# The first two projection quads of layer 1 on unscaled x, and a tile-by-tile end of the setup

## The chip, the cores and the metric

The kernel runs on one core of one Trainium2 chip. The metric is the device time of one execution in microseconds; the median of three runs before the change is 2118.67 us (2116.68 to 2120.09).

## The reference, cut to what matters

A two-layer decoder trunk takes one step for a prompt (256 rows) and eight samples of four rows each, so T = 288 rows of D = 2048. Layer 0 mixes GLA and mLSTM heads, layer 1 is a Mamba-2 mixer; both begin with an RMS norm and an input projection. Everything is float32.

```python
def _rms(x):
    return x * lax.rsqrt(jnp.mean(jnp.square(x), axis=-1, keepdims=True) + EPS)
def rmsnorm(x, w):
    return (_rms(x.astype(F32)) * w.astype(F32)).astype(x.dtype)

def c_mixer(h, s_ssm, s_conv, w_in, conv_w, conv_b, dt_bias, ...):   # layer 1
    proj = h @ w_in
    z, xbc, dt = _split(proj, (D_INNER, SSD_CONV_DIM, SSD_HEADS))
    xbc, conv_new = causal_conv(xbc, s_conv, conv_w, conv_b)
    xbc = jax.nn.silu(xbc.astype(F32))
    dt = jax.nn.softplus(dt + dt_bias)
    ...
# trunk: x = x + ab_mixer(rmsnorm(x, norm_ab), ...); x = x + c_mixer(rmsnorm(x, norm_c), ...)
```

The factor 1/rms is one number per row, so a projection of x * w that leaves it out can be multiplied by it afterwards, column by column of the transposed product.

## The kernel before, in words

x is kept transposed: `xT` is 16 tiles (k) of 128 features by 288 rows. A float32 product is made of three matmuls on rounded halves (hi and lo): w_hi*x_hi, w_hi*x_lo, w_lo*x_hi (lines 147 to 149). The weights come in *quads* of 256 columns, a quad in four *units* of four k tiles (512 KB). A unit is loaded by SP (`load_unit`), ScalarE rounds it to `w_hi` (`split_hi_unit`, line 128), VectorE makes `w_lo` (`split_lo_unit`, line 134), and TensorE runs 24 matmuls on it (`project_unit`). There are four raw slots and four split slots; the counters `split` and `used` order everything, and each engine's order is written out by hand.

`setup` transposes x, then runs quads 0 and 1 of layer 0 on x * w without 1/rms (`raw_high`, `raw_low`, lines 301 to 309), while the sum of squares and its root are made. The scaled x then takes the place of the raw x in `xn_hi` and `xn_lo`, in chunks of four tiles: ScalarE waits until TensorE has used a unit of quad 1, copies the chunk (line 513) and splits a unit of quad 2; VectorE makes the low half (line 426) and splits that unit. The block ends, and `ab_mixers` starts. Between two blocks all engines meet.

At the end of layer 0, `OutRest` runs the second half of the output projection in eight groups (`t_group`, two tiles of x each; in a loop on TensorE, ScalarE and VectorE), adds it to x (`v_group`), and sums the squares. Then come the total (line 242), the root (lines 165 to 173), the scaling of 16 tiles (line 267), the high and low halves (lines 252 and 281), and the product of the 64 gate columns (`gate_product`, 48 matmuls). Then the block ends and `ssd_mixer` starts. Its first group runs five quads: 0 and 1 are the x columns of the convolution, 2 its B and C columns, 3 and 4 are z. Beside them `Gates1` turns the gates into decay columns (48 + 11 small transposes on TensorE), VectorE runs the convolution in four taps (`v_prep` 12 to 15), ScalarE a tanh, VectorE the SiLU (`v_prep` 17), and TensorE's scan of the group begins with transposes of that result (line 2215). GpSimd loads the scan's states, `negc` and `we` once the gates are done (lines 2144, 2149, 2134).

Of the kernel before, what the change touches and what calls it, by code (L numbers as in the profile page):

```python
# [30 lines left out]
P = 128  # L31
# [75 lines left out]
def weight_sems(sem, tag):  # L107

    return dict(arrived=[sem(f"{tag}_w_arrived{j}") for j in range(RAW)], hi=sem(f"{tag}_w_hi"),
                split=sem(f"{tag}_w_split"), used=sem(f"{tag}_w_used"), turns=sem(f"{tag}_w_turns"))  # L110
# [6 lines left out]
def load_unit(sp, core, ws, quad, j, src):  # L117

    sp.wait_ge(ws["split"], quad * UNITS + (j + 1))
    sp.sem_inc(ws["turns"], 1)  # L120
    sp.dma_start(core.w_raw[:, j % RAW], src).then_inc(ws["arrived"][j % RAW], 16)

# [15 lines left out]
def project_unit(pe, core, ws, quad, j, hi, lo, kt0, banks, first, last):  # L138

    pe.wait_ge(ws["split"], quad * UNITS + (j + 1 + RAW))  # L140
    for m in range(2):
        for kk in range(UK):
            k = kt0 + UK * j + kk
            col = slice(P * m, P * m + P)
            f = first and j == 0 and kk == 0
            e = last and j == UNITS - 1 and kk == UK - 1
            pe.matmul(banks[m][:, 0:T], core.w_hi[:, j, kk, col], hi[:, k], start=f, stop=False)  # L147
            pe.matmul(banks[m][:, 0:T], core.w_hi[:, j, kk, col], lo[:, k], start=False, stop=False)  # L148
            ins = pe.matmul(banks[m][:, 0:T], core.w_lo[:, j, kk, col], hi[:, k], start=False, stop=e)  # L149
    ins.then_inc(ws["used"], 1)  # L150

# [163 lines left out]
def setup(nc, core, io, scr, ws, gw, first, r):  # L315

    with ExitStack() as tmp:
# [13 lines left out]
                 "gate_w_in gate_w_hi gate_w_lo product").split()  # L331
# [25 lines left out]
        @block.sync  # L357
        def _(sp):
            for q in range(4):
                c = slice(q * D // 4, (q + 1) * D // 4)  # L360
                sp.dma_start(xr[:, 0:2, c], io["x_prompt"][0].rearrange("(j p) c -> p j c", p=P)[:, :, c]).then_inc(x_in[q], 16)
                sp.dma_start(xr[0:TS, 2, c], io["x_sample"].rearrange("b t c -> (b t) c")[:, c]).then_inc(x_in[q], 16)
                sp.dma_start(core.w_raw[:, q], wq[:, UK * q:UK * q + UK, 0:GW]).then_inc(ws["arrived"][q], 16)
            for j in range(UNITS):
                wait_turned(sp, j)
                sp.dma_start(scr["x0T"][:, chunk(j)], xT[:, chunk(j)]).then_inc(stored[j], 16)
                load_unit(sp, core, ws, 1, j, wq[:, UK * j:UK * j + UK, 1024:1024 + GW])
            for src, slot, row in plan[5:]:
                sp.dma_start(par[row:row + src.shape[0], slot], src).then_inc(e["par_in_late"], 16)
            for quad in range(2, RAWQ + 2):  # L370
                for j in range(UNITS):
                    c0 = 2048 + (quad - 2) * GW if quad < 4 else 4096
                    load_unit(sp, core, ws, quad, j, wq[:, UK * j:UK * j + UK, c0:c0 + GW])
# [47 lines left out]
        def _(dve):  # L421
# [49 lines left out]
            for c in range(UNITS):  # L471
                swap_low(c)
            dve.wait_ge(e["normed"], UNITS)

        @block.scalar
        def _(act):
# [33 lines left out]
            for c in range(UNITS):  # L510
# [8 lines left out]
            act.wait_ge(ws["used"], 3 * UNITS)  # L519
            for m in range(2):  # L520
                ins = act.activation(first[:, 2 + m], pairs[1][m][:, 0:T], ACT.Copy)
            ins.then_inc(e["first_out"], 1)

        @block.tensor
        def _(pe):
# [47 lines left out]
            unit(1, 3)  # L573
# [172 lines left out]
def ab_mixers(nc, core, io, out, scr, g, ws):  # L746

    with ExitStack() as tmp:
# [88 lines left out]
        def _(sp):  # L837
            g0.sync(sp)
            load_head(sp, 0, 0, 0, first=4)
# [392 lines left out]
        def _(act):  # L1232
            st = Steps(act, s["act"])
            act.sem_inc(s["proj_free"], 4)  # L1234
# [255 lines left out]
        def _(dve):  # L1490
# [4 lines left out]
            for ml, h, q0, sml, sh, H in turns(dve):  # L1495
# [4 lines left out]
                if sml is None:  # L1500
                    g0.vector(dve, None, st, gb)
                for i in range(2 if sml is None else 0, 8 if ml or sml else 6):
                    for j in range(UNITS):
                        if ml is not None:
                            split_lo_unit(dve, core, ws, q0 + i + 1, j)
                        if sml is None:
                            g0.vector(dve, (i, j), st, gb)
# [116 lines left out]

class OutRest:
# [5 lines left out]
    def __init__(self, nc, core, sem, io, out, scr, op, gw, xT, sq, var, r, t1, rows):  # L1631
# [5 lines left out]
        self.saved = [sem(f"rest_saved{i}") for i in range(self.RS)]  # L1637
        self.x_in, self.dve_s, self.act_s, self.turned = (sem("rest_" + n) for n in "x_in dve act turned".split())
        self.y_rows = [sem("rest_y_rows_vector"), sem("rest_y_rows_scalar")]
        self.gw_in, self.gw_hi, self.gw_lo, self.prod = (sem("rest_" + n) for n in "gate_w_in gate_w_hi gate_w_lo product".split())  # L1640
        self.wh, self.wl = (x[:].rearrange("p k t -> p (k t)")[:, 0:KT * 64].rearrange("p (k c) -> p k c", c=64)
# [3 lines left out]
    def sync(self, sp):  # L1645
# [47 lines left out]
    def tensor(self, pe):  # L1693
# [70 lines left out]
    def scalar(self, act):  # L1764
# [15 lines left out]
        for og in range(2):  # L1780
            split_hi(act, core, ws, q0 + og + 1)
            self.a_squares(act, None, 2 * og)
        with act.Fori(1, OG // 2 - 1) as pr:
            for par in range(2):
                split_hi(act, core, ws, pr * 2 + (q0 + par + 1))
                self.a_squares(act, (None, 2 * par), pr * 4 + 2 * par)
        for og in (OG - 2, OG - 1):
            split_hi(act, core, ws, q0 + og + 1)
            self.a_squares(act, None, 2 * og)
# [3 lines left out]
        norm.scalar_r(act, st)  # L1793
# [14 lines left out]
    def vector(self, dve):  # L1808
        core, ws, q0, norm = self.core, self.op.ws, self.q0, self.norm
        st = Steps(dve, self.dve_s)  # L1810
        for og in range(2):
# [11 lines left out]
        for og in (OG - 2, OG - 1):  # L1823
            if not (self.last and og == OG - 1):
# [4 lines left out]
        if self.last:  # L1829
            norm.vector_columns(dve, core.bank[4], st)  # L1830
            dve.wait_ge(norm.root, 1)
            for n in range(0, 12, 2):
                self.rows_out(dve, lambda o, i, r: dve.tensor_scalar(o, i, r, None, ALU.mult), n)
            return

        def gate_low():
            dve.wait_ge(self.gw_hi, 1)
            dve.tensor_tensor(self.wl, self.gw[:], self.wh.bitcast(F32), ALU.subtract).then_inc(self.gw_lo, 1)

        norm.vector(dve, core.bank[4], st, gate_low)  # L1840
        dve.wait_ge(norm.done, KT // 4)
# [20 lines left out]
class Gates1:  # L1862
# [60 lines left out]
    def vector(self, dve, k, st):  # L1923
# [4 lines left out]
        if k is None:  # L1928
            dve.memset(pad[:], 0.0)
            st.then_wait(dve.tensor_copy(keep2[:], core.keep[0:64]))  # L1930
            dve.memset(keep2[:, P:P + 1], 0.0)
            dve.wait_ge(self.s_in, 32)
            dve.tensor_scalar(dt[:], B[4][0:64, 0:T], par[:, 0:1], None, ALU.add).then_inc(self.u_d, 1)
# [36 lines left out]
def ssd_mixer(nc, core, io, out, scr, g, ws):  # L1970
# [6 lines left out]
    with ExitStack() as tmp:  # L1977
# [33 lines left out]
        b_arrived = [sem(f"b_arrived{j}") for j in range(RAW)]  # L2011
# [52 lines left out]
        TAIL_STEPS = (14, 16)  # L2064

# [12 lines left out]
        def load_group(sp, gg):  # L2078
            for i in range(SL):
                if isinstance(gg, int) and gg == 0 and i == 0:  # L2080
                    continue
                for j in range(UNITS):
                    k = slice(UK * j, UK * j + UK)
                    quad = gg * SL + (Q_SSD + i)
                    if i == 2:
                        srcs = [wv[:, k, bass.ds(gg * P + (8192 + 1024 * t), P)] for t in range(2)]
                        sp.wait_ge(ws["split"], quad * UNITS + (j + 1))
                        sp.sem_inc(ws["turns"], 1)
                        for t, arrived in ((0, b_arrived[j % RAW]), (1, ws["arrived"][j % RAW])):
                            sp.dma_start(core.w_raw[:, j % RAW, :, t * P:(t + 1) * P], srcs[t]).then_inc(arrived, 16)  # L2090
# [257 lines left out]
        def _(pe):  # L2348
            for gg, G in turns(pe, True):
# [3 lines left out]
                for i in range(SL):  # L2353
                    if gg is not None:

                        n = gg * SL + (i - 1)
                        if i > 1 or (i == 1 and G is not None):
                            pe.wait_ge(s["proj_free"], n)
                    for j in range(UNITS):
# [5 lines left out]
                        if gg is not None:  # L2365
                            project_unit(pe, core, ws, gg * SL + (Q_SSD + i), j, core.xn_hi, core.xn_lo, 0, pairs[i % 2], True, True)
                            if G is None:
                                g1.tensor(pe, 4 * i + j)
# [10 lines left out]
        def a_evac(act, gg, i):  # L2379
            act.wait_ge(ws["used"], gg * (SL * UNITS) + (Q_SSD + i + 2) * UNITS)  # L2380
            if i == 0:
                act.wait_ge(s["conv_in_used"], gg + 1)
            if i == 3:
# [85 lines left out]
        def _(act):  # L2469
            st = Steps(act, s["act"])  # L2470
            for gg, G in turns(act):
# [4 lines left out]
                for i in range(SL):  # L2476
                    for j in range(UNITS):
                        if G is not None and i == 0 and j == 0:
                            a_step(act, 0, G, st)
                        if gg is not None:  # L2480
                            if i == 1:
                                act.wait_ge(b_arrived[j % RAW], gg * (16 * UNITS // RAW) + 16 * (j // RAW + 1))
                            split_hi_unit(act, core, ws, gg * SL + (Q_SSD + i + 1), j)
                            if G is None:
                                g1.scalar(act, 4 * i + j, st)
# [186 lines left out]
        def _(dve):  # L2672
            st = Steps(dve, s["dve"])
            dve.memset(cwide[:], 0.0)
            st.then_wait(dve.memset(xp[:, :, 0:3], 0.0))
            dve.sem_inc(s["conv_in_used"], 1)
            for gg, G in turns(dve):
                st.restart()
# [3 lines left out]
                if G is None:  # L2682
                    g1.vector(dve, None, st)
                for i in range(SL):
                    for j in range(UNITS):
                        if G is not None and i == 0 and j == 0:
                            v_step(dve, 0, G, st)
                        if gg is not None:
                            split_lo_unit(dve, core, ws, gg * SL + (Q_SSD + i + 1), j)
                        if G is None:  # L2690
                            g1.vector(dve, 4 * i + j, st)
                            if 4 * i + j == 6:
# [6 lines left out]
                        if gg is not None:  # L2699
                            v_prep(dve, 4 * i + j, gg, st)  # L2700
# [52 lines left out]
```

## Time and profile before

| | us |
|---|---|
| median of three runs | 2118.67 |
| the profiled execution | 2118.82 |
| its span, first to last instruction | 2117.0 |
| TensorE busy | 2019.5 (95%) |
| VectorE busy | 1424.5 (67%) |
| ScalarE busy | 1014.4 (48%) |

The busy time of an engine is the union of its instructions. Matmuls are pipelined: one of 128x288 lasts 0.30 us in the records, while the next starts 0.13 us later. A number in square brackets at the end of a timeline row is the idle time of the engine before that instruction, with what ended it. PEclk is the granted clock of TensorE, 1.00 being 2.4 GHz and 0.50 being 1.2 GHz.

### The profile page before, as it was taken

The page shows a single profiled execution, that of the slowest core. Times are in us where ns is not written, and L with a number is a line of the kernel's source. Part 1 is how long each engine was busy: PE and PEld are TensorE (multiplying, and loading weights), DVE is VectorE, ACT ScalarE, POOL GpSimd, SP SyncE. Part 2 cuts the span into 40 slices and gives each one's busy share as a digit, 9 for nine tenths or more (in the row PEclk, how much of TensorE's full clock was granted, in tenths as well). Part 3 has the DMA queues.
Part 4 walks back from the last instruction along what each step waited for, and adds up shares of the span by engine and source line. Part 5 has one row for each costly group of instructions (what it writes and reads, how often), then busy time and mean ns, then how long its engine had stood idle before and what let it go on. Part 6 is the DMA issues. An engine that isn't in the chain of part 4 may idle for free. (4 is left out here: it accounts for less than half of the span.)

```text
span 2117.0 us, 41371 instructions
## 1 busy us (share of the span) xinstructions
PE 2019.5 (95%) x15166; PEld 1900.8 (90%) x15166; DVE 1424.5 (67%) x2646; ACT 1014.4 (48%) x1554; POOL 327.4 (15%) x570
## 2 busy tenths in 40 slices
PE   8899999999999999989998799999999999999997
PEld 7899889898999999989998799898988988989997
DVE  6675665748557494766655567878888888885543
ACT  6544443444443343443334336557466574564444
POOL 2010212212102021130100021131221312201000
PEclk9999999999999999999999899999999999999998
DMA  7484858667749476585965476575665766766852
GB/s 217 122 269 143 293 178 269 208 230 230 229 140 308 126 249 216 163 318 187 323 223 171 114 205 189 173 215 179 209 201 179 214 190 203 212 216 206 281 182 85
DMA packets 339301, 437.41 MB, mean 207 GB/s; under 512 B 19592, under 2 KB 298936, under 8 KB 337692
## 3 DMA queue, kind: packets, MB, share of 16 engines
q1 hardware_dynamic: 298700, 297.85, 46.4%
q0 software_dynamic: 40224, 137.30, 19.0%
q8 instruction: 117, 1.92, 0.4%
q14 instruction: 36, 0.29, 0.0%
q10 hardware_dynamic: 224, 0.05, 0.0%
HBM read 355.05 MB, written 80.06 MB: 206 GB/s over the span
## 5 line engine op out<-in xcount | busy, mean ns | idle before, releaser
L147 PE MATMUL bank<-xn_hi,w_hi 128*128 128x288 f32 x3584 | 1087.4, 303 | 22.0 <-ACTq L1234 5.5
L148 PE MATMUL bank<-xn_lo,w_hi 128*128 128x288 f32 x3584 | 1063.2, 297 | 0.0
L149 PE MATMUL bank<-xn_hi,w_lo 128*128 128x288 f32 x3584 | 1060.0, 296 | 0.0
L134 DVE TENSOR_TENSOR w_lo<-w_raw,w_hi 128x1024 fp32r<-128x1024 f32 x512 | 622.6, 1224 | 557.7 <-ACT w_hi L128 546.0
L128 ACT ACTIVATE w_hi<-w_raw 128x1024 fp32r<-128x1024 f32 x512 | 539.8, 1059 | 851.4 <-PE bank L149 716.6
L147 PEld LDWEIGHTS bank<-xn_hi,w_hi 128*128 128x128 f32 x3584 | 678.0, 189 | 57.5 <-issue 30.0
L148 PEld LDWEIGHTS bank<-xn_lo,w_hi 128*128 128x128 f32 x3584 | 679.1, 189 | 1.6
L149 PEld LDWEIGHTS bank<-xn_hi,w_lo 128*128 128x128 f32 x3584 | 680.2, 190 | 0.0
L2140 POOL DMA_DIRECT2D out_ssm_s<-ssd_state x64 | 47.9, 756 | 301.3 <-DVE ssd_state L2579 238.6
L1468 DVE SCALAR_TENSOR_TENSOR state<-state,decay,bank 128x512 f32<-128x512 f32 x128 | 87.0, 745 | 0.0
L2413 ACT ACTIVATE ssd_state<-ssd_state,ssd_we 128x128 f32<-128x128 f32 x256 | 82.5, 414 | 0.0
L147 PE MATMUL bank<-oc_o_hi,w_hi 128*128 128x288 f32 x256 | 75.9, 297 | 0.0
L149 PE MATMUL bank<-oc_o_hi,w_lo 128*128 128x288 f32 x256 | 75.9, 297 | 0.0
L148 PE MATMUL bank<-oa_o_lo,w_hi 128*128 128x288 f32 x256 | 75.5, 295 | 0.0
L149 PE MATMUL bank<-oa_o_hi,w_lo 128*128 128x288 f32 x256 | 75.5, 295 | 0.0
L147 PE MATMUL bank<-oa_o_hi,w_hi 128*128 128x288 f32 x256 | 75.1, 293 | 0.0
L148 PE MATMUL bank<-oc_o_lo,w_hi 128*128 128x288 f32 x256 | 74.6, 292 | 0.0
L2518 DVE SCALAR_TENSOR_TENSOR ssd_conv_out<-ssd_conv_in,ssd_conv_w,ssd_conv_out 128x312 f32<-128x312 f32 x144 | 67.5, 539 | 0.0
L2134 POOL DMA_DIRECT2D ssd_state<-in_state_ssm x64 | 47.5, 750 | 83.6 <-DMA out_ssm_s<-ssd_state 77.9
L2564 DVE TENSOR_SCALAR ssd_decay<-ssd_neg_c,ssd_cols_cur 128x128 f32<-128x128 f32 (+1 forms) x256 | 58.7, 272 | 1.9
L895 POOL DMA_DIRECT2D out_mc_s<-state x64 | 35.0, 547 | 129.1 <-DVE state L1468 121.1
L148 PEld LDWEIGHTS bank<-oc_o_lo,w_hi 128*128 128x128 f32 x256 | 48.8, 191 | 0.0
(492 smaller groups left out, 2276.6 us busy)
## 6 DMA issues: line engine op xcount, KB each, us to landing
w_raw<-in_w_in_ab SPq DMA_DIRECT2D x224, 512.0 KB, 4.0
w_raw<-in_w_in_c SPq DMA_DIRECT2D x128, 512.0 KB, 4.4
w_raw<-in_w_out_ab SPq DMA_DIRECT2D x64, 512.0 KB, 4.6
w_raw<-in_w_out_c SPq DMA_DIRECT2D x64, 512.0 KB, 4.5
state<-in_state_gla POOLq DMA_DIRECT2D x64, 256.0 KB, 7.0
out_gla_s<-state POOLq DMA_DIRECT2D x64, 256.0 KB, 5.4
state<-in_state_mlstm_c POOLq DMA_DIRECT2D x64, 256.0 KB, 6.7
out_mc_s<-state POOLq DMA_DIRECT2D x64, 256.0 KB, 4.7
```

Source lines behind the costliest of these rows:

```text
L128: act.activation(core.w_hi[:, j], core.w_raw[:, j % RAW], ACT.Copy).then_inc(ws["hi"], 1)
L134: dve.tensor_tensor(core.w_lo[:, j], core.w_raw[:, j % RAW], core.w_hi[:, j].bitcast(F32), ALU.subtract).then_inc(ws["split"], 1)
L147: pe.matmul(banks[m][:, 0:T], core.w_hi[:, j, kk, col], hi[:, k], start=f, stop=False)
L148: pe.matmul(banks[m][:, 0:T], core.w_hi[:, j, kk, col], lo[:, k], start=False, stop=False)
L149: ins = pe.matmul(banks[m][:, 0:T], core.w_lo[:, j, kk, col], hi[:, k], start=False, stop=e)
L895: pool.dma_start(dst[:, kt], state[:, b, kt]).then_inc(st_out[b][kt], 16)
L1468: dve.scalar_tensor_tensor(state[:, b, kt], state[:, b, kt], dec[:, kt, b:b + 1], B[4 + g][:, :], ALU.mult, ALU.add).then_inc(s["upd_done" ...
L2134: pool.dma_start(state[:, b], ssm_in[b, bass.ds(gg * 512, 512), :].rearrange("(q p) n -> p q n", p=P)).then_inc(st_in[half], 16)
L2140: pool.dma_start(ssm_out[b, bass.ds(gg * 512, 512), :].rearrange("(q p) n -> p q n", p=P), state[:, b]).then_inc(st_out[half], 16)
L2413: ins = act.activation(state[:, b, q], state[:, b, q], ACT.Copy, scale=we[:, q, e:e + 1])
L2518: ins = dve.scalar_tensor_tensor(cy[:, m, 0:CL], xp[:, m, tap:tap + CL], w_, cy[:, m, 0:CL], ALU.mult, ALU.add)
L2564: ins = dve.tensor_scalar(PP[rows, h, c0:c1], nb[rows, h, i0:i0 + c1 - c0], cc[rows, col, h:h + 1], 0.0, ALU.add, ALU.min)
```

## The change

In the setup, the last unit of quad 1 runs tile by tile and the scaled x follows it tile by tile; the last unit of quad 2 is split, and the result of quad 1 copied out of its banks, in the next block. The load of the last unit of quad 3 moves there too.

At the layer change the loops over the output projection's groups are written out. ScalarE and VectorE make the halves of x * w for every tile as soon as it is there (32 instructions). TensorE runs quad 0 of layer 1, with the total after its second unit, the gates' product, and quad 1, all on unscaled x, in this block; the scaled x then takes its place as in the setup. The root is handed to the next block in bank 5. There VectorE multiplies the gates and the banks of quads 0 and 1 by it (8 instructions in place of ScalarE's 8 copies), and the first group begins at quad 2. The gates' transposes follow the units (2,1) and (3,0) instead of (0,3) and (1,1). SP loads quads 0, 1 and 2 before the block ends, and the last store of x stands behind quad 1's loads.

```diff
+def project_last(pe, core, ws, quad, hi, lo, banks, tile_used):
+    j = UNITS - 1
+    pe.wait_ge(ws["split"], quad * UNITS + (j + 1 + RAW))
+    for kk in range(UK):
+        ...
+        for m in range(2):
+            ...                       # the three matmuls of project_unit
+        ins.then_inc(tile_used if kk < UK - 1 else ws["used"], 1)
+def swap_high_last(act, core, ws, quad, xT, tile_used, high):
+    for kk in range(UK):
+        k = KT - UK + kk
+        ...                           # waits for tile_used, the last for used
+        act.activation(core.xn_hi[:, k], xT[:, k], ACT.Copy).then_inc(high, 1)
+def swap_low_last(dve, core, xT, high, normed):
+    for kk in range(UK):
+        ...
+        dve.wait_ge(high, UNITS + kk)
+        dve.tensor_tensor(core.xn_lo[:, k], xT[:, k], core.xn_hi[:, k].bitcast(F32), ALU.subtract).then_inc(normed, 1)
 def setup(...):                       # VectorE
-            for c in range(UNITS):
+            for c in range(UNITS - 1):
                 swap_low(c)
+            swap_low_last(dve, core, xT, e["high"], e["normed"])
                                       # TensorE
-            unit(1, 3)
+            project_last(pe, core, ws, 1, core.xn_hi, core.xn_lo, pairs[1], e["tile_used"])
 def ab_mixers(...):                   # ScalarE
-            act.sem_inc(s["proj_free"], 4)
+            act.sem_inc(s["proj_free"], 3)
+            split_hi_unit(act, core, ws, RAWQ, UNITS - 1)
+            for m in range(2):
+                ins = act.activation(g["front"][:, 2 + m], proj_banks[1][m][:, 0:T], ACT.Copy)
+            ins.then_inc(s["proj_free"], 1)
 class OutRest:                        # sync
+            for i in range(2):
+                for j in range(UNITS):
+                    c0 = 4096 + GW * i
+                    load_unit(sp, self.core, op.ws, Q_SSD + i, j, wc[:, UK * j:UK * j + UK, c0:c0 + GW])
+            norm.store(sp, self.scr["x1T"], 3)
             for j in range(UNITS):
-                load_unit(sp, self.core, op.ws, Q_SSD, j, wc[:, UK * j:UK * j + UK, 4096:4096 + GW])
-            norm.store(sp, self.scr["x1T"], 3)
+                ...
+                load_pair_unit(sp, self.core, op.ws, Q_SSD + 2, j, [wc[:, k, c0:c0 + P] for c0 in (8192, 9216)])
                                       # tensor
-            with pe.Fori(1, OG // 2) as pr:
-                self.t_group(pe, pr * 2, 0)
-                self.t_group(pe, pr * 2 + 1, 1)
-            norm.tensor_total(pe, B[4])
+            for og in range(2, OG):
+                self.t_group(pe, og, og % 2)
+            for j in range(UNITS):
+                self.t_raw(pe, 0, j)
+                if j == 1:
+                    norm.tensor_total(pe, B[5])
             pe.wait_ge(self.gw_lo, 1)
-            gate_product(pe, core, self.wh, self.wl, B[4][0:64, 0:T], norm.done, self.prod)
+            gate_product(pe, core, self.wh, self.wl, B[4][0:64, 0:T], self.raw_lo, self.prod)
+            for j in range(UNITS - 1):
+                self.t_raw(pe, 1, j)
+            project_last(pe, core, self.op.ws, Q_SSD + 1, core.xn_hi, core.xn_lo, raw_banks(core)[1], self.tile_used)
+    def v_first(self, dve, st):       # after the groups
+        ...
+        split_lo_unit(dve, core, ws, quad, 0)         # quad is 1 of layer 1
+        split_lo_unit(dve, core, ws, quad, 1)
+        ...                                           # var, Newton's step
+        dve.tensor_copy(core.bank[5][:, 0:T], norm.r[:])
+        split_lo_unit(dve, core, ws, quad, 2)
+        split_lo_unit(dve, core, ws, quad, 3)
+        for c in range(UNITS):
+            dve.wait_ge(norm.stored[c], 16)
+            ...                                       # 4 tiles scaled
+        for c in range(UNITS - 1):
+            norm.rest(dve, 4 * c)
+            split_lo_unit(dve, core, ws, quad + 1, c)
+        swap_low_last(dve, core, self.xT, norm.high, norm.done)
 def ssd_mixer(...):                   # VectorE, ahead of the first group
+            st.then_wait(dve.tensor_copy(r[:], B[5][:, 0:T]))
+            g1.vector(dve, None, st, r)
+            split_lo_unit(dve, core, ws, Q_SSD + 2, UNITS - 1)
+            for i in range(2):
+                for m in range(2):
+                    bk = raw_banks(core)[i][m]
+                    dve.tensor_tensor(xp[:, 2 * i + m, 3:3 + TP], bk[:, 0:TP], r[:, 0:TP], ALU.mult)
+                    ...                               # the 32 sample rows likewise
+                ins.then_inc(s["proj_free"], 1)
...
-                for i in range(SL):
+                for i in range(2 if G is None else 0, SL):
```

## Rows read from the trace of the kernel before

**Rows 1.** The page: span; busy time by engine; the group of line 128.

```profile
span 2117.0 us, 41371 instructions
...
PE 2019.5 (95%) x15166; PEld 1900.8 (90%) x15166; DVE 1424.5 (67%) x2646; ACT 1014.4 (48%) x1554; POOL 327.4 (15%) x570
...
L128 ACT ACTIVATE w_hi<-w_raw 128x1024 fp32r<-128x1024 f32 x512 | 539.8, 1059 | 851.4 <-PE bank L149 716.6
```

**Rows 2.** Waits of PE, whole span: line, released by, us in total, times, longest.

```profile
PE bank L290 <- DVE xn_lo L281: 10.4, 2, 9.2
...
PE bank L2215 <- DVE ssd_xbc L2531: 3.5, 1, 3.5
...
PE bank L2295 <- DVE ssd_tail L2509: 1.1, 1, 1.1
```

**Rows 3.** Timeline of PE, end of setup: start us, us, instruction, idle before.

```profile
56.84 0.29 PE L149 MATMUL bank<-xn_hi,w_lo 128*128 128x288 f32 x1
...
62.65 0.58 PE L147 MATMUL bank<-xn_hi,w_hi 128*128 128x288 f32 x1 [5.52 <-ACTq L1234]
```

**Rows 4.** Timeline of DVE, end of setup.

```profile
56.59 1.23 DVE L134 TENSOR_TENSOR w_lo<-w_raw,w_hi 128x1024 fp32r<-128x1024 f32 x1
...
59.70 1.22 DVE L134 TENSOR_TENSOR w_lo<-w_raw,w_hi 128x1024 fp32r<-128x1024 f32 x1
```

**Rows 5.** Busy time by stage: PE, PEld, DVE, ACT, POOL, then PEclk, DMA share, GB/s.

```profile
57.10:67.60 10.50, 4.98 (x22) 4.98 (x22) 5.92 (x11) 2.71 (x4) 0.00 (x0) 0.67 0.58 175
...
1060.00:1090.00 30.00, 30.00 (x229) 30.00 (x228) 14.79 (x19) 11.80 (x14) 1.73 (x2) 1.00 0.82 265
...
1158.10:1184.90 26.80, 9.38 (x50) 7.63 (x51) 18.75 (x32) 10.92 (x12) 0.00 (x0) 0.75 0.06 23
...
1184.90:1261.10 76.20, 70.81 (x545) 69.81 (x545) 45.04 (x101) 30.81 (x47) 11.90 (x19) 0.98 0.72 202
...
1262.20:1265.60 3.40, 3.40 (x16) 3.40 (x16) 3.24 (x8) 0.00 (x0) 0.00 (x0) 0.50 0.16 23
...
1218.00:1238.00 20.00, 20.00 (x152) 20.00 (x151) 7.63 (x24) 6.12 (x13) 7.65 (x11) 1.00 0.96 276
```

**Rows 6.** Timeline of PE, layer change.

```profile
1157.77 0.29 PE L149 MATMUL bank<-oa_o_hi,w_lo 128*128 128x288 f32 x1
...
1184.91 0.37 PE L147 MATMUL bank<-xn_hi,w_hi 128*128 128x288 f32 x1 [1.74 <-PEq L2719]
```

**Rows 7.** Timeline of DVE, layer change.

```profile
1164.79 0.46 DVE L256 TENSOR_SCALAR oa_var<-bank 128x288 f32<-128x288 f32 x1 [1.42 <-PE bank L242]
...
1168.99 3.52 DVE L267 SCALAR_TENSOR_TENSOR oa_xT<-oa_xT,parT,oa_r 128x288 f32<-128x288 f32 x8
...
1178.39 2.68 DVE L281 TENSOR_TENSOR xn_lo<-oa_xT,xn_hi 128x1152 fp32r<-128x1152 f32 x2
```

**Rows 8.** Lines 303 and 308 in setup: the raw halves; ns min/median/max, starts.

```profile
L303 ACT ACTIVATE xn_hi<-su_xT,parT x16: 518/520/536, 10.6 to 27.7; 128x288 fp32r<-128x288 f32 x16
...
L308 DVE SCALAR_TENSOR_TENSOR xn_lo<-su_xT,parT,xn_hi x16: 514/515/520, 11.2 to 28.3; 128x288 fp32r<-128x288 f32 x16
```

**Rows 9.** Timeline of DVE and ACT, first group of layer 1.

```profile
1247.94 2.81 DVE L2518 SCALAR_TENSOR_TENSOR ssd_conv_out<-ssd_conv_in,ssd_conv_w,ssd_conv_out 128x312 f32<-128x312 f32 x6
...
1254.76 1.77 ACT L2449 ACTIVATE ssd_conv_tanh<-ssd_conv_out 128x1872 f32<-128x1872 f32 x1 [5.62 <-DVE ssd_conv_out L2518]
...
1258.66 1.75 DVE L2527 SCALAR_TENSOR_TENSOR ssd_xbc<-ssd_conv_tanh,ssd_conv_out 128x1536 f32<-128x1536 f32 x1
```

**Rows 10.** Timeline of POOL, first group of layer 1.

```profile
1217.89 0.58 POOL L2144 DMA_DIRECT2D ssd_neg_c<-scr_negc  x1 [11.28 <-DVE ssd_cols L1967]
```

**Rows 11.** DMA issues, 1185 to 1270 us: engine, count, KB each, median us to landing.

```profile
ssd_state<-in_state_ssm POOLq DMA_DIRECT2D x8, 256.0 KB, 10.8
...
ssd_neg_c<-scr_negc POOLq DMA_DIRECT2D x1, 1152.0 KB, 9.6
...
ssd_we<-scr_we POOLq DMA_DIRECT2D x2, 64.0 KB, 8.7
```

More of the change, by code:

```diff
@@ L109, in weight_sems @@
     return dict(arrived=[sem(f"{tag}_w_arrived{j}") for j in range(RAW)], hi=sem(f"{tag}_w_hi"),
[L110 removed]
+                split=sem(f"{tag}_w_split"), used=sem(f"{tag}_w_used"), turns=sem(f"{tag}_w_turns"),
+                pair=[sem(f"{tag}_w_pair{j}") for j in range(RAW)])
 def load_unit(sp, core, ws, quad, j, src):
@@ L370, in _ @@
             for quad in range(2, RAWQ + 2):
-                for j in range(UNITS):
+                for j in range(UNITS if quad == 2 else UNITS - 1):
                     c0 = 2048 + (quad - 2) * GW if quad < 4 else 4096
@@ L518, in _ @@
                         act.activation(core.parT[:, s * P + c0:s * P + n], B[5 + s % 2][:, (s // 2) * P + c0:(s // 2) * P + n], ACT.Copy)
[L519 to L522, printed above, removed]
+            act.wait_ge(e["scaled"], UNITS)
+            swap_high_last(act, core, ws, RAWQ - 1, xT, e["tile_used"], e["high"])
         @block.tensor
@@ L1636, in __init__ @@
         self.weighed, self.raw = sem("rest_weighed"), sem("rest_raw_rows")
-        self.saved = [sem(f"rest_saved{i}") for i in range(self.RS)]
+        self.saved = [sem(f"rest_saved{i}") for i in range(self.RS)] if self.last else []
         self.x_in, self.dve_s, self.act_s, self.turned = (sem("rest_" + n) for n in "x_in dve act turned".split())
@@ L1779, in scalar @@
             return
-        for og in range(2):
+        for og in range(OG):
             split_hi(act, core, ws, q0 + og + 1)
+            for k in (2 * og, 2 * og + 1):
+                act.wait_ge(norm.ready, k + 1)
+                raw_high(act, core, self.xT, C_NC, k).then_inc(self.raw_hi, 1)
             self.a_squares(act, None, 2 * og)
[L1783 to L1789, printed above, removed]
+        quad = Q_SSD + 1
         act.wait_ge(self.gw_in, 16)
@@ L1792, in scalar @@
         act.activation(self.wh, self.gw[:], ACT.Copy).then_inc(self.gw_hi, 1)
-        norm.scalar_r(act, st)
+        split_hi_unit(act, core, ws, quad, 0)
+        split_hi_unit(act, core, ws, quad, 1)
+        act.wait_ge(norm.var_ok, 1)
+        rsqrt_act(act, norm.r[:], norm.var[:], st).then_inc(norm.r0, 1)
+        split_hi_unit(act, core, ws, quad, 2)
+        split_hi_unit(act, core, ws, quad, 3)
+        for c in range(UNITS - 1):
+            act.wait_ge(norm.scaled, c + 1)
+            act.wait_ge(ws["used"], (quad + 1) * UNITS + c + 1)
+            act.activation(core.xn_hi[:, 4 * c:4 * c + 4], self.xT[:, 4 * c:4 * c + 4], ACT.Copy).then_inc(norm.high, 1)
+            pair_arrived(act, ws, 0, c)
+            split_hi_unit(act, core, ws, quad + 1, c)
+        act.wait_ge(norm.scaled, UNITS)
+        swap_high_last(act, core, ws, quad, self.xT, self.tile_used, norm.high)
     def v_group(self, dve, og, par):
@@ L1823, in vector @@
         for og in (OG - 2, OG - 1):
-            if not (self.last and og == OG - 1):
+            if og < OG - 1:
                 split_lo(dve, core, ws, q0 + og + 1)
@@ L2086, in load_group @@
                         srcs = [wv[:, k, bass.ds(gg * P + (8192 + 1024 * t), P)] for t in range(2)]
[L2087 to L2090, printed above, removed]
+                        load_pair_unit(sp, core, ws, quad, j, srcs)
                     else:
@@ L2475, in _ @@
                     continue
-                for i in range(SL):
+                if G is None:
+                    pair_arrived(act, ws, 0, UNITS - 1)
+                    split_hi_unit(act, core, ws, Q_SSD + 2, UNITS - 1)
+                    g1.scalar(act, 0, st)
+                for i in range(2 if G is None else 0, SL):
                     for j in range(UNITS):
```

135 lines of the change are left out of this document (103 added, 32 removed).

## The prediction

> **What bounds the kernel now.** The page comes first [rows 1]: TensorE is busy for 2019.5 of 2117.0 us, so at most 97.5 us of idle time can be won, and a change pays only where TensorE waits, or where its clock is low. The list of its waits is next [rows 2]: the longest one by far, 10.4 us in two pieces, is that of the gates' product for the low half of the scaled x (line 281), at the layer change. The list also names the two waits in the first group of layer 1 that matter below: 3.5 us for the convolution's result and 1.1 us for its tails. Then the timelines of the two places. At the setup's end TensorE ends at 56.84 + 0.29 = 57.1 and goes on at 62.65 [rows 3]. At the layer change it ends at 1158.1 and reaches quad 0 of layer 1 at 1184.9 [rows 6]. Last the stages as sums [rows 5]: of the 26.8 us of the layer change it is busy for 9.4, at a granted clock of 0.75; after the setup's end the clock is 0.67 over 10.5 us; in the 76.2 us of the first group TensorE is busy for 70.8. In a stage that is full, 229 matmuls start in 30.0 us [rows 5], one each 0.131 us, so a unit of 24 takes 3.14 us.
>
> **The setup's end.** What ends last there is VectorE: its split of quad 2's last unit ends at 59.70 + 1.22 = 60.9 [rows 4], and TensorE starts 1.7 us after that [rows 3]; this is the price of the block change. With the change this split is gone from the setup, and the low half of the last chunk comes in four tiles. VectorE is free for them at 56.59 + 1.23 = 57.8 [rows 4]. Eight operations of that shape took 3.52 us [rows 7], 0.44 each, so four end at 57.8 + 1.8 = 59.6. ScalarE isn't later: its copy of the last tile, at most 0.52 us [rows 8] after TensorE's end at 57.1, is done by 57.8. The block ends 1.3 us sooner. The bounds are 0 (each tile waits for its own release and the four take as long as the chunk and the split did) and 2.7 us (VectorE follows ScalarE at once and ends at 58.2). In four pieces the low half costs 1.8 us instead of 1.34 [rows 7]; this is in the sum.
> What is put off is hidden: the split of the unit, 1.06 us on ScalarE [rows 1] and 1.2 on VectorE, and two copies. They stand first on ScalarE and behind the gates' few operations on VectorE in the next block, and TensorE needs them after three units, 9.4 us. Quad 3's last load now waits on SP behind six small loads and that split; TensorE reaches its unit seven units, 22 us, into the block. If that cover were gone, each us late would be a us lost.
> The clock of 0.67 over 10.5 us [rows 5] is half speed for 6.9 us, in which TensorE worked nearly all of its 5.0 us; that costs 2.5 us. The idle time falls from 5.5 to 4.2 us only. I count nothing back; the bounds are 0 and 2.5.
>
> **The layer change.** From 1158.1 TensorE now has work at once: eight units (25.1 us), 48 matmuls of the gates (6.3), and the total (0.5, an estimate from two float32 matmuls of 288 columns). That is 31.9 us, to 1190.0. Is it fed? The raw halves cost ScalarE 16 times 0.52 and VectorE 16 times 0.515 us [rows 8], one us each per group of four units. In a stage of 30 us VectorE is busy for 14.8 and ScalarE for 11.8 [rows 5], so it hides. The last two tiles wait for the last group's sum at 1158.1: two additions, two raw halves on either engine, a split and two sums, some 4 us. TensorE wants them with its fourth unit at 1168: 6 us to spare. The root took 4.2 us from variance to scaling [rows 7]; now it stands behind the total at 1164.4, the gates' weights and two splits, at about 1171. Two splits (2.5) and 16 scalings at 0.44 (7.0) end at 1180.6, and the first chunk is scaled at about 1175. TensorE releases the first chunk of raw x only at 1180.6, behind quad 0, the gates and one unit. So the root, which bounded this stage, is hidden.
> The last store of x stands behind quad 1's loads on SP, the last of which waits for quad 0's last split at 1161; VectorE's scaling of the last chunk, which waits for that store, comes at 1179.
> The tail is as in the setup. TensorE releases chunk 2 at 1186.9; ScalarE copies it (about VectorE's 1.34) and splits a unit (1.06); VectorE makes the low half from 1188.2 (1.34), splits the unit (1.23), and makes four tiles (1.8): 1192.5. With the block change of 1.7 the next block starts at 1194.2. TensorE idles for 4.2 us here, in place of 20.
>
> **The first group.** Before, it took 76.2 us from 1184.9 to the transposes that wait for the convolution [rows 2, 5]; TensorE was busy for 70.8. Eight units less are 45.7 us. To this come the clock and the last wait. After an idle time like this one I count one piece at half speed, as at 1262.2, 3.4 us at 0.50 [rows 5]: 1.7 us lost (bounds 0 and 3.4). For the last wait, take both chains from the end of quad 3's first unit. TensorE has seven units and some transposes, 22 + 2.4 us. VectorE has five splits (6.2), four taps at no more than 2.8 (11.2), the tanh between (1.8), the last product (1.8) [rows 9], the decay columns and small ones, 23 to 26 us. They end level, and I take a wait of 1.5 us; the bounds are 0 and the 4.6 of before [rows 2]. The gates, formerly beside quads 0 and 1, now have to fit beside quad 2 with 8 products from the banks (2.6 us by 0.44 and less each); before, VectorE was busy for 45.0 of 76.2 us with all of it [rows 5]. The stage takes 45.7 + 1.7 + 1.5 = 48.9 us, to 1243.1, and gains 1261.1 - 1243.1 = 18.0 us.
> After it, 3.4 us at half clock followed the wait of 3.5 us [rows 5]. A wait of 1.5 us should spare that: 1.7 us (bounds 0 and 1.7). From there TensorE bounds every group, and the lead is kept to the end.
>
> **The sum.** 1.3 + 18.0 + 1.7 = 21.0 us. The profiled execution took 2118.82 us, 1.8 more than its span, and stands 0.15 above the median of the runs; 2118.67 - 21.0 = 2097.7 us.
>
> **Rivals.** *The loads crowd the shorter group.* GpSimd's loads of decay rows, `we` and states, 3.3 MB [rows 11], start when the gates are done: at 1217.9 before [rows 10], 43 us ahead of 1261.1, and by the order of the code about 30 us into the new block, only 19 us ahead. In the 20 us from 1218 the DMA engines were busy at 0.96 [rows 5], and weights share them. For it: the waits of 1.1 and 3.5 us [rows 2] came behind that stretch. Against: the weights of quads 2 and 3 are all in by then. If those waits come back and the clock drops again, 4.6 - 1.5 + 1.7 = 4.8 us are lost: 2102.5 us.
> The Trainium skill, DMA: Bandwidth & Descriptors, section "Issuing engines are not separate DMA queues", says that transfers issued by different engines run on the same 16 DMA engines and interleave. By that rule GpSimd's transfers slow SP's even though they have a queue of their own; no run here shows it for the new order.
> *The clock doesn't fall.* If TensorE keeps its full clock over both block changes, 2.5 and 1.7 us come back: 2093.5 us. Against: 5.5 us of idle cost it in the setup.
> *It doesn't fill.* If the raw halves or the splits of quad 0 come late, so that TensorE still waits for the root, only the setup's part remains: 2117.4 us. Against: the 6 us to spare.
> *Slower: the scan's first loads decide.* `we` is read with the convolution's last product, some 14 us after its issue in the new order; it landed after 8.7 us, the states after 10.8 [rows 11]. Each us beyond 14 is lost, as VectorE stands still and TensorE behind it. Where the landing takes more than 14 + 21 = 35 us the gain is gone; at 40 us the time is 2123. Only a queue four times as slow as here would do it.
>
> **How the numbers follow.** Forecast 0.62, crowding 0.16, the clock 0.12, not filled 0.05, slower 0.05. The forecast's own range is 2095 to 2101. With the first two rivals and the bounds of waits and clock, 2091 to 2106 us should hold the time 8 times in 10. About 0.2%, 4.2 us, is what a measurement of this kernel can tell: faster 0.91, the same 0.04, slower 0.05.
>
> **What would show it.** In the profile after: TensorE's two waits for lines 281 and 242 gone; one gap of about 4 us at the layer change, 32 us after 1157; the transposes of line 2215's kind about 18 us sooner, with a wait of 0 to 3 us; the setup's gap at 4.2 us. The prediction is wrong where the gap stays at 10 us or more, or where the first group takes over 54 us from its start to those transposes.

## The result and the profile after

The changed kernel took 2106.32 us (median; 2105.04 to 2109.23, 4 runs) beside 2119.38 us of the kernel before on the same chip: ratio 0.994, 95% interval 0.9924 to 0.9955. It is faster, as forecast, but by 13.1 us where 21.0 were predicted, and it stands just above the range. Three later timings of the same kernel, made as the measure for the experiments, had medians of 2099.45, 2101.84 and 2103.94 us (ratios 0.990, 0.9905, 0.9925), while the kernel before stayed at 2119.0 to 2120.7. The mean of all 19 runs is 2102.9 us, that of the 41 runs before 2119.6: a gain of 16.7 us. Some 4 us of the forecast are truly missing by this mean. The mean of the first timing lies 4.8 us above that of the 15 later runs, more than the scatter of runs within a timing (2.5 us) explains; no run shows why.

The page of the changed kernel answers to [rows 1]: TensorE is as busy as before, only the idle time is less.

```profile
span 2107.8 us, 41336 instructions
...
PE 2021.7 (96%) x15166; PEld 1904.5 (90%) x15166; DVE 1432.7 (68%) x2679; ACT 1019.8 (48%) x1568; POOL 327.4 (16%) x570
```

Its waits of TensorE from 1150 to 1262 us answer to [rows 2]. The wait for the low half (10.4 us) and the one for the total (line 242, 5.4 us) are gone, that for the convolution fell from 3.5 to 1.4, and there is a new one, for z; the gap of the block change, 4.0 us, is the other that is left:

```profile
PE bank L161 <- ACT ssd_z L2524: 4.1, 1, 4.1
...
PE bank L2344 <- DVE ssd_xbc L2668: 1.4, 1, 1.4
```

TensorE's timeline at the two places and behind them (start us, us, instruction, idle before) answers to [rows 3, 6]: the setup's gap, the gap at the layer change, the transposes of x that end the first group, and the first matmul behind them.

```profile
61.19 0.37 PE L161 MATMUL bank<-xn_hi,w_hi 128*128 128x288 f32 x1 [3.54 <-ACTq L1282]
...
1197.01 0.58 PE L161 MATMUL bank<-xn_hi,w_hi 128*128 128x288 f32 x1 [3.97 <-PEq L2872]
...
1245.65 1.09 PE L2344 MATMUL bank<-ident,ssd_xbc 128*128 128x128 f32 x8 [1.35 <-DVE ssd_xbc L2668]
...
1250.82 0.61 PE L161 MATMUL bank<-xn_hi,w_hi 128*128 128x288 f32 x1 [4.08 <-ACT ssd_z L2524]
```

Its stages as sums answer to [rows 5] (stretch, length; busy of PE, PEld, DVE, ACT, POOL; granted clock, DMA share, GB/s): the layer change from the end of the out projection at 1160.7, the first group, and the 11 us behind it. The layer change is full up to its gap (32.3 of 36.3 us) and the first group is full (47.3 of 48.7). Behind it TensorE stands for 4.1 us and then works at 1.2 GHz: 34 matmuls in 11.35 us, the transposes among them.

```profile
1160.70:1197.00 36.30, 32.34 (x242) 32.02 (x242) 28.38 (x46) 18.93 (x24) 0.00 (x0) 0.98 0.37 110
1197.00:1245.65 48.65, 47.29 (x353) 46.56 (x353) 38.82 (x104) 20.04 (x28) 11.91 (x19) 0.91 0.72 208
1245.65:1257.00 11.35, 7.27 (x34) 7.04 (x35) 6.62 (x18) 2.76 (x5) 0.00 (x0) 0.70 0.73 221
```

What z waited for is on ScalarE's timeline. Its copies of z out of the banks of quad 4 (line 2524) stand behind the splits of the last two units of the next quad, and these waited 4.61 and 1.39 us for their weights.

```profile
1246.66 1.06 ACT L142 ACTIVATE w_hi<-w_raw 128x1024 fp32r<-128x1024 f32 x1 [4.61 <-DMA w_raw<-in_w_in_c]
1249.11 1.06 ACT L142 ACTIVATE w_hi<-w_raw 128x1024 fp32r<-128x1024 f32 x1 [1.39 <-DMA w_raw<-in_w_in_c]
1250.07 0.69 ACT L2524 ACTIVATE ssd_z<-bank 128x288 f32<-128x288 f32 x2
```

GpSimd's first loads, which stood 43 us ahead of the transposes [rows 10], now stand 17 us ahead of them, right beside these two weight units:

```profile
1228.36 0.58 POOL L2273 DMA_DIRECT2D ssd_neg_c<-scr_negc  x1 [15.91 <-DVE ssd_cols L2099]
...
1230.19 5.93 POOL L2263 DMA_DIRECT2D ssd_state<-in_state_ssm  x8
```

The kernel before had the same crowding, which the rows ahead of the prediction do not show. Four weight units that SP issued beside GpSimd's loads, from 1219.8 to 1229.4 us, landed after 11.6 to 15.1 us (median 14.0), the one issued at 1216.6 after 3.8. ScalarE waited 6.46 us for one of them, and copies out of banks (line 2388, at 1235.4) stood behind that split. TensorE worked without a break meanwhile [rows 5, 1218 to 1238]: it wasn't in need of these banks yet.

```profile
w_raw<-in_w_in_c SPq DMA_DIRECT2D x4, 512.0 KB, 14.0
...
1234.47 1.06 ACT L128 ACTIVATE w_hi<-w_raw 128x1024 fp32r<-128x1024 f32 x1 [6.46 <-DMA w_raw<-in_w_in_c]
```

All profiles side by side, worked out from the traces (us): from the start to ScalarE's first split of quad 3; to the end of layer 0's out projection; to the first transpose of x in the first group; to the first split of quad 78, the second quad of the second group; to that of quad 112; to the end.

```
                 setup  layer 0  change+1st group  behind it  groups    end    span
before           68.36  1089.71       103.01          5.84    588.45  261.63  2116.99
after            66.24  1094.45        84.96         11.30    588.62  262.18  2107.75
after_again      65.83  1092.21        82.54          9.69    588.70  263.52  2102.50
after_third      66.56  1090.66        85.22         11.53    588.81  262.05  2104.83
after_fourth     65.31  1091.93        82.61         11.96    588.69  262.14  2102.64
setup_only       65.33  1092.71       105.25          4.31    588.56  261.56  2117.72
layer_only       68.17  1091.98        84.15         11.37    588.71  261.67  2106.05
evac_first       65.22  1096.42        85.16          5.05    587.95  262.03  2101.84
early_states     65.19  1092.71        85.22          4.59    588.74  262.05  2098.49
late_states      66.62  1094.55        85.21          5.14    588.71  262.09  2102.32
evac_early       65.91  1088.40        84.17          4.32    588.71  262.07  2093.58
evac_late        66.21  1091.27        84.79          4.32    588.74  262.14  2097.47
double_states    66.62  1084.55        85.01         11.55    588.74  262.03  2098.50
whole_chunk      66.97  1088.88        85.87         11.90    588.69  261.81  2104.13
```

Two things are to be seen. The column "behind it" has two levels, about 5 and about 11 us, by kernel and not by chance. And layer 0, whose code the change leaves alone, takes 1084.6 to 1096.4 us from one execution to the next; that column is taken for chance, since it varies without order over the kernels, and a single profile can't be used to judge a few us in it.

### The profile page after: what moved, and what is told of

It is laid out like the page before. It is cut to its first block and busy times, and to the rows that moved or that the text cites. A ratio compares the mean times of both kernels' runs of the same rounds, so it can differ in the third digit from the quotient of the medians.

```text
span 2107.8 us, 41336 instructions
## 1 busy us (share of the span) xinstructions
PE 2021.7 (96%) x15166; PEld 1904.5 (90%) x15166; DVE 1432.7 (68%) x2679; ACT 1019.8 (48%) x1568; POOL 327.4 (16%) x570
## 3 DMA queue, kind: packets, MB, share of 16 engines
q1 hardware_dynamic: 298700, 297.85, 46.6%
```

## The experiments

The theory: setup, layer change and first group are as predicted, and the missing us are given back right behind them, because GpSimd's loads crowd the weights of the next quad, and ScalarE, which works in order, holds z's banks behind them. The rivals: the weights are late because SP issues them late, behind VectorE's taps; the late weights bound TensorE themselves; the loss lies in layer 0, or is chance.

**The changed kernel again** (after_again, after_third, after_fourth), timed beside the other kernels as their measure.

> The changed kernel once more, for a second profile. In its first profile the lead over the kernel before fell from 2.1 us at quad 3 of layer 0 to minus 4.3 us at quad 68, through waits of ScalarE for weights near 680 us and extra pieces at half clock, in code that the change does not touch. If that is chance of one execution, this profile keeps more of the lead there (say within 2 us of 2.1 at quad 68), and the 4.1 us wait of TensorE for z at about 1250 us comes again, because that is the order of the code. If layer 0 is really hurt by the change, about minus 4 us shows again at quad 68. Time expected: 2105 to 2107 us.

> The changed kernel a third time: its first timing stood 13 us under the kernel before (2106.3), its second 20 us (2099.5), with the kernel before at the same time in both (2119.4 and 2119.8). If the difference is chance of single executions (waits of layer 0 for weights, and pieces of half clock, each some 2 to 3 us), this timing lies between them, 2098 to 2106, and single runs spread over that range. If it belongs to the chip or the hour of a timing, all runs lie at one of the two.

> The changed kernel as the measure for the other runs of this call. Its three timings so far have medians of 2106.3, 2099.5 and 2101.8 us, and each profiled execution is the slowest or second slowest of its runs. Expected 2099 to 2103 us; in the profile a wait for z of 3.5 to 4.5 us and, from the transposes of x to quad 78, 9.5 to 11.5 us.

Measured: 2099.45 (2097.41 to 2103.97), 2101.84 (2097.84 to 2106.30), 2103.94 us (2101.58 to 2105.42). Single runs spread over 2097 to 2106; two of the four runs of the first timing lie above all of them, the other two at 2105.0 and 2106.0. That the difference is chance of single executions, as was expected of after_third, is not shown. The wait for z came in every profile (3.6, 4.3, 4.9 us). The loss in layer 0 did not come again in its first size.

**The setup's part alone**: of the diff, only the setup and what the next block takes over from it.

> The kernel before with only the setup's part of the change. The prediction's term is 1.3 us with 0 to 2.5 from the clock; the first profile of the changed kernel shows 1.5 us less idle time and one piece of half clock less, together 2.1 us. Expected 2117.3 by the term, 2116.9 to 2117.5; if layer 0 behind the setup is hurt by the moved load, 2121 to 2124.

Measured: 2116.63 against 2119.82 us, ratio 0.9986 (0.9975 to 0.9996): 3.0 us in the middle of the interval, which reaches from 0.8 to 5.3. In the profile 3.0 us are gained up to quad 3. Layer 0 took 3.0 us longer in this profile, within what that column varies by; the timing, 3 us below the kernel before, shows no hurt.

**The layer change's part alone**: the rest of the diff.

> The kernel before with only the layer change's part of the change. The prediction's terms for it are 18.0 and 1.7 us: 2099 us where both hold, 2101 to 2104 where the loads take back 3 to 5 us behind the first group. With the setup's part at 1.3 to 3 us, it should lie by that much above the changed kernel of the same call.

Measured: 2104.28 us (ratio 0.9923; 0.9904 to 0.9941), 2.4 above the changed kernel beside it. The setup's gap is back at 5.51 us; the wait for z is there with 4.4 us. So the give-back belongs to the layer change's part.

**z's copies first.**

```
+    if G is None and (i, j) == (4, 2):
+        a_evac(act, gg, i)
     split_hi_unit(act, core, ws, gg * SL + (Q_SSD + i + 1), j)
...
-    if j == UNITS - 1:
+    if j == UNITS - 1 and not (G is None and i == 4):
         a_evac(act, gg, i)
```

> The changed kernel, with ScalarE copying z of quad 4 of the first group of layer 1 ahead of its last two weight splits instead of behind them. Theory (ScalarE waits in order for two late weight loads, and TensorE waits for the banks behind them): the 4.1 us wait of TensorE at about 1250 us goes, and the 6.8 us at half clock after it with it (3.4 us); 4 to 7.5 us faster than the changed kernel, 2099 to 2102 us. Rival (the late weights themselves bound TensorE there, the copies only stand in the same queue): TensorE then waits for the splits of the next quad in place of the copies, and the time stays within 1 us of the changed kernel, 2106. Rival (the lead given back is lost elsewhere and the wait had slack): also 2106.

Measured: 2097.67 us beside 2099.45, intervals of the ratios 0.9874 to 0.9905 and 0.9885 to 0.9915: the medians alone do not tell them apart, and the 4 to 7.5 us that were expected did not show in them. The profile tells. The wait for z is gone, TensorE goes on 0.84 us behind the start of the transposes, at full clock, and the piece behind the first group takes 5.05 us in place of 9.7 to 12.0. The late weights, which still land after 14.0 and 12.5 us, do not bound TensorE. Its timeline:

```profile
1246.81 1.09 PE L2344 MATMUL bank<-ident,ssd_xbc 128*128 128x128 f32 x8 [1.36 <-DVE ssd_xbc L2670]
1247.65 0.38 PE L161 MATMUL bank<-xn_hi,w_hi 128*128 128x288 f32 x1
```

**Half of the states sooner, half of the states later.** The first moves `load_state(pool, 0, 1)` from its place behind the first half to the one behind the store of `we`, 21 us up in the profile; the second keeps its place and adds a wait:

```
     load_state(pool, 0, 0)
+    pool.wait_ge(s["tanh"], 1)
     load_state(pool, 0, 1)
```

> The changed kernel, with GpSimd's load of the second half of the states (1 MB of the 3.3 MB) issued some 16 us sooner, behind the store of we. Theory (these loads crowd the weight loads): the landing of the two late weight units, 14 and 12.5 us, shrinks by about 1 MB at some 330 GB/s, 3 us; ScalarE's wait of 4.6 and 1.4 us shrinks with it, and TensorE's 4.1 us wait for z to about 1; 3 to 6 us faster than the changed kernel, 2100 to 2103. Rival (the loads are late because SP issues them late, behind VectorE's taps of the convolution): the landing stays at 12 us and more and the time within 1 us of 2106.

> The changed kernel, with GpSimd's load of the second half of the states held back until the tanh of the convolution of the first group, some 8 us later than now. Theory (the loads crowd the last two weight units of the next quad): the landing of 14 and 12.5 us shrinks, as when the half is loaded sooner, and TensorE's wait for z goes from about 4 to 1 us or less in the profile. A second effect against it: the half lands some 8 us later; it is wanted with step 7, some 30 us behind, so that costs nothing. Rival (issue order on SP, not crowding): landing 12 us and more, the wait stays at 3.5 to 4.1 us.

Measured: 2099.23 and 2096.63 us, beside 2099.45 and 2101.84 of the changed kernel. The first, 0.2 us, is a miss of its expectation (3 to 6) in the timing; what the two edits do is read from the profiles. DMA issues, one weight unit each (size, us to landing): the two late units in the changed kernel and with the half held back. The three units issued before them landed after 3.8 to 4.5 us.

```profile
w_raw<-in_w_in_c SPq DMA_DIRECT2D x1, 512.0 KB, 13.8
...
w_raw<-in_w_in_c SPq DMA_DIRECT2D x1, 512.0 KB, 12.3
```

```profile
w_raw<-in_w_in_c SPq DMA_DIRECT2D x1, 512.0 KB, 11.2
...
w_raw<-in_w_in_c SPq DMA_DIRECT2D x1, 512.0 KB, 8.7
```

One MB less beside them takes 2.6 and 3.6 us off; an estimate from the 296 GB/s that the DMA engines moved in the changed kernel from 1232 to 1248 us is 3.5 us for 1.05 MB. Sooner does the same (11.0 and 8.2 us). The wait for z goes to 0.5 us with the half later and to nothing with it sooner. SP issued both units at the same distance ahead of the transposes as in the changed kernel (12.8 and 8.8 us), so crowding is shown. SP does issue the first of the two 5.6 us behind the unit before it, where TensorE uses one in 3.14: some 2.5 us late, behind a tap of VectorE; that share wasn't tried.

**A dose: the second half of the states loaded twice.**

```
+    for b in range(4, 8):
+        pool.dma_start(state[:, b], ssm_in[b, 0:512, :]...).then_inc(s["st_extra"], 16)
     load_state(pool, 0, 0)
+    pool.wait_ge(s["st_extra"], 64)
     load_state(pool, 0, 1)
```

> The changed kernel with the second half of the states of the first group loaded twice (1 MB more, ahead of the rest): a dose of crowding. Theory: 1 MB at about 330 GB/s is 3 us more on the landing of the two weight units, and TensorE's wait for z grows from about 4 to about 7 us; the time rises by 2 to 4 us over the changed kernel of this call. Rival (issue order, not crowding): the wait stays at 3.5 to 4.5 us and the time the same within 1 us.

Measured: 2103.12 us, and a wait of 4.5 us: the theory's 7 us did not come, and the numbers are those of the rival, issue order. But that rival can't give the landings of the two edits above, where the issue stayed as it was. Four weight units in a row show what the dose did:

```profile
w_raw<-in_w_in_c SPq DMA_DIRECT2D x1, 512.0 KB, 14.8
...
w_raw<-in_w_in_c SPq DMA_DIRECT2D x1, 512.0 KB, 12.7
...
w_raw<-in_w_in_c SPq DMA_DIRECT2D x1, 512.0 KB, 14.0
...
w_raw<-in_w_in_c SPq DMA_DIRECT2D x1, 512.0 KB, 12.2
```

The two that ScalarE, and behind it TensorE, waits for are as late as before (13.8 to 14.7 and 11.8 to 13.1 us); the next two take 14.0 and 12.2 us where they took 9.5 and 8.2, and TensorE doesn't wait for them. The dose came too late for the first two: by the added wait GpSimd sent the further MB only from 1234.7 us on, 11.4 and 7.4 us behind their issue and 3.4 and 5.3 us ahead of their landing. It shows crowding on the next two, and leaves open what it would do to the first two if it were sent sooner. The Trainium skill, DMA: Bandwidth & Descriptors, section "Queues, rings and completion order", says that a DMA engine takes turns between its queues, a packet at a time. In the changed kernel, from 1225 to 1250 us, GpSimd's queue took 46.6% and SP's 38.1% of the engines' time, so both did move side by side; that they take turns by packets is shown by no run here.

**Tile by tile undone**: the last chunk swapped in one piece, at both places.

```
...
-        act.activation(core.xn_hi[:, k], xT[:, k], ACT.Copy).then_inc(high, 1)
+            act.activation(core.xn_hi[:, k:KT], xT[:, k:KT], ACT.Copy).then_inc(high, UK)
...
-        dve.wait_ge(high, UNITS + kk)
+            dve.wait_ge(high, UNITS - 1 + UK)
...
```

> The changed kernel with the last chunk of four tiles swapped in one piece on ScalarE and VectorE again, at the setup's end and at the layer change, in place of tile by tile (TensorE's order of the last unit stays). By the tile timings, ScalarE's chunk of 1.1 and VectorE's of 1.34 us stand behind TensorE's end, in place of one tile on each (0.5 and 0.45): each gap 1 to 1.5 us longer, 4.9 to 5.5 us in place of 3.97 at the layer change, and 1 us or so at the setup's end; 2 to 3 us slower in all, at the edge of what the timing can tell. Rival (the four pieces cost VectorE as much as they save): both gaps within 0.4 us of the changed kernel's.

Measured: gaps of 4.11 us (3.53 in after_fourth) and, below, 4.63 (3.97): 0.6 and 0.7 us longer, between the two expectations. The time, 2105.11 against 2103.94 us, agrees and does not tell by itself.

```profile
1192.85 0.58 PE L161 MATMUL bank<-xn_hi,w_hi 128*128 128x288 f32 x1 [4.63 <-PEq L2872]
```

**Both remedies together**: z's copies first, with the half of the states sooner or later.

> The changed kernel with both edits: z's copies ahead of the last two splits, and the second half of the states loaded 16 us sooner. Each edit alone took the 3.6 to 4.1 us wait for z and the half clock behind it out of its profile (5 to 6.5 us from the transposes of x to quad 78), but only 0 to 2 us out of the median. If the wait is there in every execution, both together cannot take more than either alone, and the time is 4 to 6 us under the changed kernel of the same call; if it is there in the profiled execution above all, 0 to 2 us.

> The changed kernel with z's copies ahead of the last two splits and the second half of the states held back until the tanh: the candidate for a better version. By the profiles of either edit alone the stage from the transposes of x to quad 78 takes 4.3 to 5.2 us in place of 9.7 to 11.5. If unprofiled executions have the same wait, 5 to 6 us under the changed kernel of this call; if less of it, as the four kernels with these edits so far say (mean 2098.1 against 2100.8 us), 2 to 3 us: 2096 to 2099 us.

Measured: 2096.32 us (2095.05 to 2103.84; ratio 0.9896) beside 2101.84, and 2095.68 us (2089.77 to 2098.94; ratio 0.9881, 0.9865 to 0.9898) beside 2103.94: the last beats both kernels. In its profile the same 11.35 us behind the first transpose hold 86 matmuls in place of 34, at a granted clock of 1.00 in place of 0.70; 52 more at 0.131 us are 6.8 us:

```profile
1242.27:1253.62 11.35, 11.35 (x86) 11.14 (x87) 10.35 (x25) 4.47 (x6) 1.81 (x4) 1.00 0.88 261
```

The five kernels with a remedy have a mean of 2097.4 us over 22 runs, the changed kernel timed beside them 2101.9 over 15: 4.5 us, with a standard error of 1.0. That is the price of the give-back in the timings, roughly, for beside the three timings one by one it is 1.5, 3.8 and 8.4 us; the profiles say 6.4 on average (11.1 less 4.7 behind the first group).

## Why the prediction was wrong, point by point

**The setup's end: right, a little small.** VectorE ends its four tiles at 59.83 us (59.6 predicted), the gap is 3.54 us (4.2), and in all four profiles one piece at half clock of 3.4 us followed in place of 6.8 (none in setup_only and early_states). Up to quad 3 the four profiles gain 2.4 us on average; 1.3 was the term and 0 to 2.5 for the clock its bound.

**The layer change: right.** From the end of the out projection to the new block 36.3 us (36.1 predicted), the gap 3.97 us (4.2), TensorE fed throughout, and the root hidden. The total, for which 0.5 us were estimated without a row, did take 0.5 (from 1166.92 to 1167.53 us, less one matmul of 0.13). *It doesn't fill* is out.

**The first group: right in its total, in part by luck.** 48.65 us (48.9) with a wait of 1.35 us (1.5). The clock is the uncertain part: the granted clock of the group was 0.91 here and 0.96 in after_fourth, where the stage took 46.3 us. At 0.91 it cost 4.3 us where 1.7 were counted with a bound of 3.4; at 0.96 it cost 1.6. Without clock and wait the stage takes 43.0 to 43.3 us in the four profiles, not 45.7: the 70.8 us of before that this came from stood at a granted clock of 0.98 over 76.2 us [rows 5] and so held 1.5 us of half clock already; the remaining 1 us stays unexplained. In this profile the two errors cancel. Layer change and first group gained 18.1 us in this profile and 19.2 on average; 18.0 was predicted. *The clock doesn't fall* is out: in all four profiles it fell after both block changes.

**After it: the step that failed.** The prediction said: "After it, 3.4 us at half clock followed the wait of 3.5 us [rows 5]. A wait of 1.5 us should spare that: 1.7 us (bounds 0 and 1.7). From there TensorE bounds every group, and the lead is kept to the end." The wait did shrink, but 3.6 to 4.9 us for z's banks came 5 us later, and 3.4 to 6.8 us at half clock with it: 11.1 us on average to quad 78, where 5.84 - 1.7 = 4.1 were counted. That is 7 us too much. The term of 1.7 itself held: where a remedy took the wait for z away, the piece took 4.3 to 5.1 us. What failed is the last sentence, that nothing behind the first group makes TensorE wait: such a wait was put at nothing. From quad 78 on the lead was kept but for 1.1 us on average.

The cause stood among the rivals with a chance of 0.16: GpSimd's loads, 19 us ahead (17 measured) at full DMA. It was set aside with the words "the weights of quads 2 and 3 are all in by then". That is true and beside the point: at that time the weights of the *next* quad are on their way, and ScalarE's splits of them stand ahead of z's copies, which free the banks. The trace of before had such a split waiting 6.46 us already, and TensorE had no wait meanwhile, only the 1.1 us for the tails behind it [rows 2]; the shorter group moved them to where the banks are needed. The waits that the rival named, for the tails and the convolution, did not come back (1.4 us in every profile, crowded or not). That its price, 4.8 us, is near the 4.5 that the remedies won is luck, for it was made up of those waits. The rule of the Trainium skill (DMA: Bandwidth & Descriptors, section "Issuing engines are not separate DMA queues") that transfers of different engines share the same DMA engines, which the prediction put beside this rival, agrees with the trace: 13.8 us to landing in place of 3.8.

**Slower: the scan's first loads** did not decide: `we` is read at 1245.8 us without a wait.

**The sum** of the four profiles: setup +1.1 over its term, layer change and first group +1.2, behind it -7.0, the rest of layer 1 -1.1; layer 0, 2.6 us longer than in the one profile of before, is left out as chance. From 21.0 that leaves 15.2 us; 19 runs measured 16.7. The forecast's time, 2097.7 us, is reached once the give-back is taken out (2097.4). For the 3.4 us by which the first timing's median lies above the mean of all runs no cause in the kernel is seen; it stays open.

## What to carry over

When a stage is made shorter, list every transfer that keeps its place in time while the stage's end moves towards it, and ask what runs beside it *then*, for the next step too. On an engine that works in order, put what frees banks ahead of what waits for a DMA. And take more than one profile of before: where unchanged code varies by 12 us, a term of a few us is read from its own stage.

## What was not expected of the hardware

A weight unit of 512 KB that lands after 3.8 us without GpSimd's loads took 14 us beside them, in the kernel before as well as in the changed one. And the same gap of 3.97 us was followed by a granted clock of 0.91 over the first group in one execution and 0.96 in another of the same kernel.
